# An encoder step on 8 cores: first loads reordered, rows 10 and 11 turned earlier, chunk 0's k and q placed among tile 6's outputs

## The chip, the cores and the metric

The kernel runs on all 8 cores of one Trainium2 chip. Every core computes one prompt stream (4096 frames of width 1024) and one sample stream (32 frames), with no exchange between cores. The metric is device microseconds of the slowest core, as a median of runs. A core has TensorE (PE, matmul), VectorE (DVE), ScalarE (ACT), GpSimd (POOL), SyncE (SP), and 16 DMA engines that all of its transfers share. TensorE's clock is granted at one of two levels, 1.2 or 2.4 GHz; the views show it as a share of full speed.

## The reference, cut to what matters

```
layer 0: h = rmsnorm(x); proj = h @ w_in -> u, q, k, v, g_pool, g_att
         pool = multi_scale_pool(u, windows 2/4/8/16) @ w_mix * scale
         att  = softmax(q k^T / 8 + bias(rel)) v   over the own 64-frame chunk and the 8 before
         y = [pool * silu(g_pool), att * silu(g_att)] @ w_out;  x = x + rmsnorm(y)
layer 1: h = rmsnorm(x); q, k, v, o, z, gates = h @ w_in
         mLSTM in chunks: h_t from C, n, m (matrix memory), then C, n, m updated
         y = (layernorm(h_t) * gain * sigmoid(o) * silu(z)) @ w_out;  x = x + rmsnorm(y)
```

Outputs are both streams after two layers and the new caches and states of both.

## The kernel before

The prompt is cut into 32 row blocks of 128 frames ("rows" 0 to 31) and 8 tiles of 4 rows. In layer 0, a row g is loaded (`ld`), squared and summed on ACT (`sq`), its factor taken on POOL, scaled to bf16 on ACT (`h`), and turned so that features lie on partitions: rows 0 to 7 by TensorE (`hTp`), later rows by a DMA transpose that SP issues (`hT`). Tile m's projections are items of about 1.7 us of TensorE time each: `V`, `k`, `u`, `q`, `gp`, `ga`. Layer 0 runs in rounds r = 0 to 7. Round r does the attention of tile r in 20 groups (head pair hp, band part j): `qk` (scores), an exp on ACT, a product with the bias table E4 on DVE, and one group later `pv` (value product); `norm` ends a head pair. Between `qk` and `pv` stand items of other work: the projections of tile r+1 and the output projections `out` of tile r-1. After an `out`, `y` and `post` on DVE scale it and add the residual, which was loaded by `xq`; then SP stores it to x1d. `xq` has two buffers: the load for row g waits until the store of row g-2 has landed.

Layer 1 works chunk by chunk (128 rows): `k`, `q`, `v`, `o`, `z`, `gate` projections, `S`, `ro` (read-out), `ln`, `hc`, `upd` (update of the memory Cf), `out`. Its weights come as bf16 from a copy in DRAM (`wl`) and are scaled by DVE in eight pieces (`ws`).

The order is written out once. `plan` makes one list of steps for both layers, and each of the five engines walks the same list and issues its own part of each step, so a step's place in the list fixes its place in every engine's in-order queue. `l1_order` is a generator whose steps are drawn into the list with `("second",)`. `round_items` gives the items of a round; a loop in `plan` hands them out to the groups by cost (`goal`). TensorE's results of items go round a ring of four PSUM banks, so an item waits until the item four before it has been read out.

Names that the change touches: `first`, `w0` (load of one layer 0 weight of 1024 KB in bf16 by POOL's queue), `wu` (its scaling on DVE), `consts` (SP's loads of mask and bias), `e4` (8 exps on ACT and, waiting for them, one product on DVE, which make E4), `prepare(n)` (`sq`, `h` of chunk n and the load of chunk n+2), `mend0` (the point in the list up to which layer 0's buffers must be done before `hT` of chunk 3 and the load of the v weights may go).

## Time and profile before

| | us |
|---|---|
| median of 3 runs | 1521.66 (1519.15 to 1523.16) |
| the profiled execution | 1519.95 |
| its longest core, core 3: span | 1518.4 |
| the other cores' spans | 1509.8 to 1515.3 |
| PE busy on core 3 | 1422.5 (94%) |
| DVE, ACT, POOL busy | 924.3, 826.9, 294.0 |
| mean granted clock, core 3 | 0.983 |

The views are of core 3. The profiled execution is 1.71 us under the median and 1.55 us over its own span. PE is busy in 94% of the span, so the span minus PE's busy time, 96 us, is all that PE waits, and the clock takes a little more. A group of instructions is named by line, engine, operation, and output<-inputs.

### The profile page before, as it was taken

How to read it: one execution, taken by the hardware profiler on the slowest of the kernel's cores; microseconds unless marked ns; L12 is line 12 of the kernel's file. 1: busy time of each engine (PE TensorE's matmuls, PEld its weight loads, DVE VectorE, ACT ScalarE, POOL GpSimd, SP SyncE). 2: the span in 40 equal slices, each digit the busy share in tenths (PEclk: the TensorE clock that was granted, in tenths of full speed). 3: DMA queues.
4: the chain of work that ended last, by engine and by line, in shares of the span. 5: the costliest groups of instructions: out<-in, count | busy, mean ns of one | idle time of the engine just before them, and what ended most of it. 6: DMA issues, size and time to landing. Idle time of an engine off the chain costs nothing.

```text
span 1518.4 us, 32371 instructions; the slowest of 8 cores (1509.8 to 1518.4 us)
## 1 busy us (share of the span) xinstructions
PE 1422.5 (94%) x10207; PEld 762.8 (50%) x10207; DVE 924.3 (61%) x2132; ACT 826.9 (54%) x1431; POOL 294.0 (19%) x551
## 2 busy tenths in 40 slices
PE   4999699999999999788999999999999999999995
PEld 2444244444444444344565656565655555554552
DVE  2456365655655556665666666657566666666664
ACT  4355365657565657455554645555556555454442
POOL 3133132414142303120111111111111111110101
PEclk9999899999999999898999999999999999999998
DMA  9937648494866567754544434352534233431223
GB/s 207 185 58 116 139 96 193 91 210 83 202 108 164 110 186 231 234 166 116 114 91 98 100 95 93 105 112 78 112 84 105 74 100 85 91 100 57 65 64 112
DMA packets 202296, 183.32 MB, mean 121 GB/s; under 512 B 156365, under 2 KB 167909, under 8 KB 201362
## 3 DMA queue, kind: packets, MB, share of 16 engines
q1 hardware_dynamic: 181986, 146.44, 37.8%
q0 software_dynamic: 20144, 34.81, 13.7%
q8 instruction: 87, 1.43, 0.4%
q14 instruction: 79, 0.65, 0.1%
HBM read 128.82 MB, written 50.79 MB: 118 GB/s over the span
## 4 chain that ended last, share of the span: by engine, by line
PE 80%; DMA 6%; DVE 4%; issue 4%; ACT 3%; POOL 2%; SPq 1%; DVEq 0%; ACTq 0%; POOLq 0%
PE pD L1750 29%; PE pD L876 13%; PE pD L1760 8%; PE pD L884 8%; PE pD L1729 5%; PE pD L891 4%; PE pS L939 3%; PE pN L1805 2%; DMA W<-h 2%; PE pN L953 2%; PE pS L1792 2%; DMA xr<-x1d 1%; DMA W<-w0in 1%; ACT ex L1119 1%; PE pD L1740 1%
## 5 line engine op out<-in xcount | busy, mean ns | idle before, releaser
L1750 PE MATMUL pD<-W,hTa 128*128 128x512 bf16 x1152 | 270.3, 384 | 6.3 <-DVE mixedT L1331 3.2
L1750 PE MATMUL pD<-W,hTb 128*128 128x512 bf16 (+1 forms) x960 | 222.6, 381 | 0.0
L876 PE MATMUL pD<-W 128*128 128x512 bf16 x896 | 207.5, 382 | 3.6 <-DVE W L1283 3.1
L1347 DVE TENSOR_TENSOR ex<-ex,E 128x512 bf16<-128x512 bf16 (+2 forms) x156 | 83.5, 536 | 163.2 <-ACT ex L1119 163.1
L1750 PEld LDWEIGHTS pD<-W,hTa 128*128 128x128 bf16 x1152 | 112.0, 99 | 130.3 <-issue 14.5
L1119 ACT ACTIVATE ex<-pS 128x1024 bf16<-128x1024 f32 (+3 forms) x156 | 154.2, 988 | 36.2 <-PE pS L939 33.6
L1750 PEld LDWEIGHTS pD<-W,hTb 128*128 128x128 bf16 (+1 forms) x960 | 91.7, 98 | 101.7 <-issue 3.8
L876 PEld LDWEIGHTS pD<-W 128*128 128x128 bf16 x896 | 84.1, 98 | 105.6 <-issue 15.6
L2132 DVE SCALAR_TENSOR_TENSOR Cf<-Cf,gsb,pN 128x257 f32<-128x257 f32 x256 | 112.2, 479 | 39.4 <-PE pN L1805 37.7
L884 PE MATMUL pD<-W 128*128 128x512 bf16 x480 | 115.2, 390 | 18.3 <-DMA W<-h 13.2
L2188 POOL TENSOR_TENSOR ln<-ln,nhalf 128x2 f32<-128x2 f32 (+1 forms) x66 | 47.0, 712 | 424.8 <-DVE ln L2110 424.8
L1946 ACT ACTIVATE junk<-pD 128x512 bf16<-128x512 f32 (+1 forms) x66 | 39.4, 596 | 161.9 <-PE pD L1760 160.7
L1760 PE MATMUL pD<-W,outT 128*128 128x512 bf16 (+1 forms) x528 | 126.1, 383 | 1.0 <-DMA outT<-outm 1.0
L891 PE MATMUL pD<-W,mixedT 128*128 128x512 bf16 x512 | 119.6, 382 | 0.0
L1925 ACT ACTIVATE Cb<-Cf,gsb 128x514 bf16<-128x514 f32 x128 | 85.4, 719 | 0.3 <-DVE Cf L2132 0.2
L1936 ACT ACTIVATE hc<-pS,ln 128x256 f32<-128x256 f32 (+1 forms) x132 | 67.0, 560 | 29.5 <-DVE ln L2116 29.5
L884 PEld LDWEIGHTS pD<-W 128*128 128x128 bf16 x480 | 44.7, 99 | 76.1 <-issue 30.3
L1847 ACT ACTIVATE ktok<-pD 128x512 bf16<-128x512 f32 (+1 forms) x66 | 39.1, 593 | 78.8 <-PE pD L1750 78.8
L1890 ACT ACTIVATE to<-pD 128x512 f32<-128x512 f32 (+1 forms) x66 | 39.4, 596 | 77.0 <-PE pD L1750 75.5
L1760 PEld LDWEIGHTS pD<-W,outT 128*128 128x128 bf16 (+1 forms) x528 | 51.5, 98 | 58.1 <-issue 4.2
L2059 DVE TENSOR_TENSOR wv<-pD,gsb 128x512 bf16<-128x512 f32 (+1 forms) x66 | 45.8, 694 | 56.5 <-PE pD L1750 56.1
L953 PEld LDWEIGHTS pN<-Vr,ex 128*128 128x128 bf16 x1200 | 56.4, 98 | 45.3 <-issue 13.7
(209 smaller groups left out, 2307.9 us busy)
## 6 DMA issues: line engine op xcount, KB each, us to landing
xq<-xp SPq DMA_DIRECT2D x32, 512.0 KB, 5.0
x1d<-xq SPq DMA_DIRECT2D x32, 512.0 KB, 4.8
xr<-x1d SPq DMA_DIRECT2D x32, 512.0 KB, 4.5
xq<-x1d SPq DMA_DIRECT2D x32, 512.0 KB, 4.8
yp<-xq SPq DMA_DIRECT2D x32, 512.0 KB, 2.6
xr<-xp SPq DMA_DIRECT2D x30, 512.0 KB, 6.4
w1b<-w1in POOLq DMA_DIRECT2D x48, 256.0 KB, 5.5
W<-w1b POOLq DMA_DIRECT2D x6, 2048.0 KB, 10.8
```

What stands on the lines that cost most here:

```text
L876: i = e.matmul(out=out, lhsT=w[:, kc, c * 128:(c + 1) * 128], rhs=rhs[:, kc, :], start=kc == 0, stop=kc == 7)
L884: i = e.matmul(out=bank(key)[0:nt, :], lhsT=lhs[:, kc, :], rhs=w[:, kc, :], start=kc == 0, stop=kc == 7)
L891: i = e.matmul(out=bank(key)[0:nt, :], lhsT=chunk(kc), rhs=W[:, 3, kc, hf * 512:(hf + 1) * 512], start=kc == 0, stop=kc == 7)
L953: t = e.matmul(out=pN[:, hh, i * 65:(i + 1) * 65], lhsT=ex[:, b, hh, i * 128:(i + 1) * 128], rhs=Vr[:, blk, 2 * hp + hh, :], start=j == 0 ...
L1119: e.activation(out=ex[:, b, :, c0:512], in_=pS[:, :, c0:512], func=AF.Exp, scale=0.125).then_inc(*S["a_exp"].tick(s[1:]))
L1347: e.tensor_tensor(out=x, in0=x, in1=t, op=ALU.mult).then_inc(*S["v_PT"].tick(s[1:]))
L1729: i = e.matmul(out=ring(s)[:, f4 * 128:f4 * 128 + nt], lhsT=w1("q")[:, kc, fc * 128:(fc + 1) * 128], rhs=hT1(c)[:, kc, 0:nt], start=kc == ...
L1750: i = e.matmul(out=ring(s)[0:nt, :], lhsT=hT1(c)[:, kc, 0:nt], rhs=w[:, kc, :], start=kc == 0, stop=kc == 7)
L1760: i = e.matmul(out=ring(s)[0:nt, :], lhsT=outT[:, kc, 0:nt], rhs=w[:, kc, :], start=kc == 0, stop=kc == 7)
L1925: e.activation(out=Cb[:, sl2(c), hh, :, :], in_=CF(c)[:, hh, :, :], func=AF.Copy, scale=gsb[:, par(tile_of(c)), k:k + 1]).then_inc(*S["a_C ...
L1936: i = e.activation(out=hc[0:nt, hh * 256:(hh + 1) * 256], in_=pS[0:nt, b, 0:256], func=AF.Identity, scale=ln[0:nt, 3, hh:hh + 1], bias=ln[ ...
L2132: e.scalar_tensor_tensor(out=CF(c)[:, hh, cc, :], in0=CF(c)[:, hh, cc, :], scalar=gsb[:, par(tile_of(c)), k:k + 1], in1=pN[:, cc, 0:257], ...
```

## The change

The diff has six edits. (1) At the start, the POOL-issued loads of the weights q, u, gp and ga move from behind rows 0 and 1 to behind the factors of rows 5 and 7; `sq` of a row goes ahead of `h` of the row before; `consts` goes behind row 8's load; `e4` goes from ahead of tile 0's four q items to behind them. (2) Row 10's `h`, load and transpose move to the end of round 0, and row 11's to behind round 1's second V item. (3) In rounds 2 to 6 `h` and the transpose of the tile's third row move behind the first half of the second `out`, the fourth row's behind the V item. (4) The loop may take more items ahead of a head pair's first `pv` until they cost 1.5. (5) In round 7, chunk 0's `k` and `q` items go between the outputs of tile 6 and of the mixes, `xq` of rows 28 and 29 ahead of `mend0`. (6) In layer 1 `prepare(4)`, `(5)` and `(6)` come 3, 6 and some 30 steps later.

```diff
@@ outs_of
-        ahead = [("call", ("xq", g))] if m == NMT - 1 else []
+        ahead = [("call", ("xq", g))] if m == NMT - 1 and j >= 2 else []
@@ round_items, r == 0
-            items += gp[1:2] + [("call", ("wo", 2), ("wo", 3))] + gp[2:] + [("call", ("sq", 11))]
+            items += gp[1:2] + [("call", ("wo", 2), ("wo", 3))] + gp[2:] + [("call", ("sq", 11), ("h", 10), ("ld", 12), ("hT", 10))]
@@ round_items, r == NMT - 1
-            outs[4:4] = [("call", ("xq", 4 * r - 2))]
-            outs[7:7] = [("call", ("xq", 4 * r - 1))]
-            line = items[:2] + go + items[2:] + [("call", ("wl", "o"), ("wl", "z"))] + outs + mixes + [("mend0",), ("call", ("wl", "v"))] + go + kq + kq + go + kq + kq
+            xqs = [[("call", ("xq", 4 * r - 2 + i))] for i in range(4)]
+            line = items[:2] + go + items[2:] + [("call", ("wl", "o"), ("wl", "z"))] + outs[:4] + go + kq + xqs[0] + outs[4:6] + kq + xqs[1] + outs[6:]
+            line += kq + mixes[:2] + xqs[2] + kq + mixes[2:] + xqs[3] + [("mend0",), ("call", ("wl", "v"))] + go
@@ round_items, other rounds
-            items += nxt["V"][:2] + [("out", "s", 0), ("out", "s", 1)]
+            items += nxt["V"][:2] + [("call", ("h", 11), ("ld", 13), ("hT", 11)), ("out", "s", 0), ("out", "s", 1)]
...
-        items.append(("call", ("h", g + 2), ("ld", g + 4), ("hT", g + 2)))
-        items += outs_of(r - 1, 1)
-        items.append(("call", ("h", g + 3), ("ld", g + 5), ("hT", g + 3)))
...
+            items += outs_of(r - 1, 1) + v[:half - 1] + [("call", ("xq", 4 * r - 2))] + v[half - 1:half]
+        else:
+            o = outs_of(r - 1, 1)
+            items += o[:1] + [("call", ("h", g + 2), ("ld", g + 4), ("hT", g + 2))] + o[1:] + v[:half - 1]
+            items += [("call", ("h", g + 3), ("ld", g + 5), ("hT", g + 3), ("xq", 4 * r - 2))] + v[half - 1:half]
@@ plan, start
     first(0, 2)
-    step("w0", "q")
-    step("w0", "u")
     first(1, 3)
     step("ld", 4)
     step("ld", 5)
-    step("w0", "gp")
-    step("w0", "ga")
...
-    first(2, 6)
+    step("sq", 2)
+    step("sq", 3)
+    step("h", 2)
+    step("ld", 6)
+    turned(2)
...
+    step("consts")
     step("sq", 7)
+    step("w0", "u")
+    step("w0", "gp")
+    step("w0", "ga")
     step("h", 7)
...
+    for c in range(4):
+        dense(("q", 0, c))
     step("e4")
     step("s_bias")
-    for c in range(4):
-        dense(("q", 0, c))
@@ plan, the loop over groups
-            while items and done < goal:
+            while items and (done < goal or beside < 1.5 and pending and pending[0][2] == 0):
@@ l1_order
-    prepare(4)
     put(("o", 0, 0))
     put(("z", 0, 0))
     put(("S", 0))
-    prepare(5)
+    prepare(4)
...
     put(("o", 0, 1))
+    prepare(5)
     put(("z", 0, 1))
...
-        if s[0] not in ("k", "S"):
+        if s[0] not in ("k", "S", "sq", "h", "ld"):
...
+    prepare(6)
```

Line numbers in the changed kernel are 9 or 10 higher from layer 0's build on. Three places show what moves.

ACT at the end of the start phase (kR holds keys, qT queries, E the bias table E4, W<-pD of 128x512 the pool branch's u). Before:

```order
L1038 CAST kR<-pD 128x512 [waits s_pe_bank] x4
L1063 ACTIVATE E<-xq,c_t 128x256 [waits s_v_e4,s_d_bias,s_a_h]
L1063 ACTIVATE E<-xq,c_t 128x256 x7
L1038 CAST qT<-pD 128x512 [waits s_pe_bank] x4
L1038 CAST W<-pD 128x128 [waits s_pe_bank]
```

The same place in the changed kernel:

```order
L1047 CAST kR<-pD 128x512 [waits s_pe_bank] x4
L1047 CAST qT<-pD 128x512 [waits s_pe_bank] x4
L1072 ACTIVATE E<-xq,c_t 128x256 [waits s_v_e4,s_d_bias,s_a_h]
L1072 ACTIVATE E<-xq,c_t 128x256 x7
L1047 CAST W<-pD 128x128 [waits s_pe_bank]
```

The eight exps went behind the four read-outs of q. On DVE nothing moved there; in the changed kernel its queue reads (`L1292` is the scaling of a weight, here u's and gp's):

```order
L1313 CAST E<-ysb 128x8x128 [waits s_d_mask,s_a_h]
L1313 CAST E<-ysb 128x8x128
L1315 TENSOR_TENSOR E<-E,ysb 128x8x128 [waits s_a_e4]
L1292 TENSOR_SCALAR W<-W,c_t 128x512 [waits s_v_e4,s_d_wu]
L1292 TENSOR_SCALAR W<-W,c_t 128x512 x7
```

SP at the end of layer 0, from the transpose of tile 7's head pair 0 on (L1593 is `xq`, L1597 the store to x1d, L2230 the transpose of layer 1's chunk 3). Before:

```order
L1564 DMA_TRANSPOSE mixedT<-att 128x4x128 [waits s_v_att,s_pe_out,s_d_aT1]
L1593 DMA xq<-xp 128x1024 [waits s_d_y1]
L1597 DMA x1d<-xq 128x1024 [waits s_v_res] x2
L1564 DMA_TRANSPOSE mixedT<-att 128x4x128 [waits s_v_att,s_d_aT0]
L2230 DMA_TRANSPOSE hTb<-h 128x8x128 [waits s_a_h,s_pe_bank,s_pe_S,s_a_bank,s_a_tanh,s_v_gate,s_v_pool,s_v_mix,s_g_sum,s_d_o0,s_d_o1,s_d_o2,s_d_o3,s_d_1h1]
```

The same place in the changed kernel:

```order
L1573 DMA_TRANSPOSE mixedT<-att 128x4x128 [waits s_v_att,s_pe_out,s_d_aT1]
L1602 DMA xq<-xp 128x1024 [waits s_d_y1]
L1606 DMA x1d<-xq 128x1024 [waits s_v_res]
L1573 DMA_TRANSPOSE mixedT<-att 128x4x128 [waits s_v_att,s_d_aT0]
L1606 DMA x1d<-xq 128x1024 [waits s_v_res]
L1602 DMA xq<-xp 128x1024 [waits s_d_y0]
L1602 DMA xq<-xp 128x1024 [waits s_d_y1]
L2239 DMA_TRANSPOSE hTb<-h 128x8x128 [waits s_a_h,s_pe_bank,s_pe_S,s_a_bank,s_a_tanh,s_v_gate,s_v_pool,s_v_mix,s_g_sum,s_d_o0,s_d_o1,s_d_o2,s_d_o3,s_d_1h1]
```

Two more `xq` loads, the second of which waits for the store just ahead of it, now stand before chunk 3's transpose.

ACT at the start of layer 1, from the last square of layer 0's outputs on (L1864 `sq`, L1871 `h`, L1890 the tanh of o and z, L1925 the copy of the memory). Before:

```order
L1864 ACTIVATE junk,ms<-xr 128x1024 [waits s_d_1x0,s_a_post]
L1871 ACTIVATE h<-xr,rs 128x1024 [waits s_g_rs,s_d_1h0]
L1890 ACTIVATE to<-pD 128x512 [waits s_pe_bank]
L1890 ACTIVATE tz<-pD 128x512 [waits s_pe_bank]
L1864 ACTIVATE junk,ms<-xr 128x1024 [waits s_d_1x1,s_a_sq]
L1871 ACTIVATE h<-xr,rs 128x1024 [waits s_g_rs,s_d_1h1]
L1925 ACTIVATE Cb<-Cf,gsb 128x514 [waits s_g_zero,s_v_m]
L1925 ACTIVATE Cb<-Cf,gsb 128x514 x3
L1890 ACTIVATE to<-pD 128x512 [waits s_pe_bank]
L1890 ACTIVATE tz<-pD 128x512 [waits s_pe_bank]
L1864 ACTIVATE junk,ms<-xr 128x1024 [waits s_d_1x0,s_a_sq]
L1871 ACTIVATE h<-xr,rs 128x1024 [waits s_g_rs,s_d_1h0]
```

The same place in the changed kernel:

```order
L1899 ACTIVATE to<-pD 128x512 [waits s_pe_bank]
L1899 ACTIVATE tz<-pD 128x512 [waits s_pe_bank]
L1873 ACTIVATE junk,ms<-xr 128x1024 [waits s_d_1x0,s_a_post]
L1880 ACTIVATE h<-xr,rs 128x1024 [waits s_g_rs,s_d_1h0]
L1934 ACTIVATE Cb<-Cf,gsb 128x514 [waits s_g_zero,s_v_m]
L1934 ACTIVATE Cb<-Cf,gsb 128x514 x3
L1899 ACTIVATE to<-pD 128x512 [waits s_pe_bank]
L1873 ACTIVATE junk,ms<-xr 128x1024 [waits s_d_1x1,s_a_sq]
L1880 ACTIVATE h<-xr,rs 128x1024 [waits s_g_rs,s_d_1h1]
L1899 ACTIVATE tz<-pD 128x512 [waits s_pe_bank]
```

Chunks 4 and 5 follow the tanhs instead of leading them, and chunk 6's pair has left this stretch.

## Rows read from the trace of the kernel before

**Rows 1.** Who PE waited for: total us, times, longest.

```profile
PE pD L884 <- DMA W<-h: 13.2, 2, 12.7
...
PE pS L939 <- ACT ex L1119: 10.2, 11, 1.5
```

**Rows 2.** Timeline 64 to 80 us: start, us, engine, group [idle before <-releaser].

```profile
65.67 3.30 ACT L1063 ACTIVATE E<-xq,c_t 128x256 bf16<-128x256 f32 x8
...
69.07 1.23 DVE L1306 TENSOR_TENSOR E<-E,ysb 128x1024 bf16<-128x1024 bf16 x1 [6.78 <-ACT E L1063]
...
70.47 6.39 DVE L1283 TENSOR_SCALAR W<-W,c_t 128x512 bf16<-128x512 bf16 x24 [0.18 <-DVE E L1306]
...
72.10 0.58 ACT L1038 CAST qT<-pD 128x512 bf16<-128x512 f32 x1 [1.14 <-PE pD L876]
...
72.92 7.07 PE L876 MATMUL pD<-W 128*128 128x512 bf16 x32
```

**Rows 3.** Timeline of the start phase: matmuls right after idle time.

```profile
20.17 3.57 PE L884 MATMUL pD<-W 128*128 128x512 bf16 x8 [5.10 <-DVE W L1283]
...
42.35 8.75 PE L876 MATMUL pD<-W 128*128 128x512 bf16 x32 [3.15 <-DVE W L1283]
```

**Rows 4.** DMA issues of 13.9, 14.4, 166.2, 168.5, 647.1 us: KB, us to landing.

```profile
xr<-xp SPq DMA_DIRECT2D x1, 512.0 KB, 7.6
...
W<-w0in POOLq DMA_DIRECT2D x1, 1024.0 KB, 55.2
...
W<-h SPq DMA_TRANSPOSE x1, 10.9
...
x1d<-xq SPq DMA_DIRECT2D x1, 512.0 KB, 9.9
...
hTb<-h SPq DMA_TRANSPOSE x1, 3.1
```

**Rows 5.** Timeline 164 to 184 us, the start of round 1.

```profile
166.18 2.21 SPq L1553 DMA_TRANSPOSE W<-h  x1
...
177.28 3.57 PE L884 MATMUL pD<-W 128*128 128x512 bf16 x8 [12.71 <-DMA W<-h]
...
180.65 2.96 PE L891 MATMUL pD<-W,mixedT 128*128 128x512 bf16 x8
```

**Rows 6.** Who waited for layer 0's DMA transposes (line 1553): us, times.

```profile
  ACT h L1074: 5.6, 4
```

**Rows 7.** Timeline 626 to 654 us, the end of layer 0.

```profile
626.18 1.98 SPq L1564 DMA_TRANSPOSE mixedT<-att  x1
...
631.72 0.58 PE L923 MATMUL pD<-pooledT,wmixb 128*128 128x512 bf16 x1 [2.49 <-DVE ysb L1250]
633.19 1.28 DVE L1258 SCALAR_TENSOR_TENSOR xq<-ysb,prs,xq 128x1024 f32<-128x1024 f32 x1 [1.62 <-DMA xq<-xp]
634.39 2.72 DVE L1331 SCALAR_TENSOR_TENSOR mixedT<-pD,c_t,gpT 128x512 bf16<-128x512 f32 x4
635.49 3.57 PE L1750 MATMUL pD<-W,hTa 128*128 128x512 bf16 x8 [3.19 <-DVE mixedT L1331]
...
651.08 0.41 PE L953 MATMUL pN<-Vr,ex 128*128 128x65 bf16 x8 [1.64 <-DVE ex L1347]
...
653.30 3.63 PE L1750 MATMUL pD<-W,hTa 128*128 128x512 bf16 x16
```

**Rows 8.** Timeline 678 to 703 us, the start of layer 1.

```profile
678.66 1.28 ACT L1890 ACT_TABLE_LOAD   x1
...
680.70 3.16 PE L1750 MATMUL pD<-W,hTa 128*128 128x512 bf16 x8 [2.18 <-ACT to L1890]
...
692.79 1.06 ACT L1864 ACTIVATE junk<-xr 128x1024 bf16<-128x1024 f32 x1 [4.05 <-DMA xr<-x1d]
...
696.62 0.37 PE L1805 MATMUL pN<-wv,ktok 128*128 128x257 bf16 x1 [4.11 <-DVE Cf L2132]
...
697.57 5.62 PE L1750 MATMUL pD<-W,hTa 128*128 128x512 bf16 x16
```

More of the change, by code:

```diff
@@ L275, in round_items @@
         items += outs_of(r - 1, 0)
+        v = nxt["V"]
+        half = len(v) // 2
         if r == 1:
             items.append(("call", ("xq", 1)))
-        items.append(("call", ("h", g + 2), ("ld", g + 4), ("hT", g + 2)))
-        items += outs_of(r - 1, 1)
-        items.append(("call", ("h", g + 3), ("ld", g + 5), ("hT", g + 3)))
-        v = nxt["V"]
-        half = len(v) // 2
-        items += v[:half - 1] + [("call", ("xq", 4 * r - 2))] + v[half - 1:half]
+            items += outs_of(r - 1, 1) + v[:half - 1] + [("call", ("xq", 4 * r - 2))] + v[half - 1:half]
[3 more added lines that the diff above has]
+            items += [("call", ("h", g + 3), ("ld", g + 5), ("hT", g + 3), ("xq", 4 * r - 2))] + v[half - 1:half]
         items += outs_of(r - 1, 2) + v[half:] + outs_of(r - 1, 3)
@@ L332, in plan @@
     dense(("V", 0, 0))
-    first(2, 6)
+    step("sq", 2)
[3 more added lines that the diff above has]
+    turned(2)
     dense(("V", 0, 1))
-    first(3, 7)
-    step("consts")
     step("sq", 4)
-    step("h", 4)
+    step("h", 3)
+    step("ld", 7)
+    turned(3)
     dense(("V", 0, 2))
     step("sq", 5)
+    step("w0", "q")
+    step("h", 4)
+    dense(("V", 0, 3))
     step("h", 5)
-    dense(("V", 0, 3))
     banks.ring(("s_hT",))
@@ L402, in plan @@
         spread = len(groups) + 1
+        beside = 0.0
         for n, (hp, j) in enumerate(groups):
@@ L412, in plan @@
                     pv(*pending.pop(0))
+                beside = 0.0
             goal = total * (n + 1) / spread + (1.6 if r + 1 == NMT else -0.2)
-            while items and done < goal:
+            while items and (done < goal or beside < 1.5 and pending and pending[0][2] == 0):
                 done += cost(items[0])
+                beside += cost(items[0])
                 dense(items.pop(0))
+            beside = 0.0
             if pending:
@@ L594, in l1_order @@
     yield
-    for s in (("k", 0, 0), ("k", 0, 1)):
+    for s in (("k", 0, 0), ("k", 0, 1), ("q", 0, 0), ("q", 0, 1)):
         put(s)
@@ L600, in l1_order @@
     yield
-    for s in (("q", 0, 0), ("q", 0, 1)):
-        put(s)
-        yield
     put(("start",))
```

## The prediction

> **What bounds the kernel now.** I read the busy times first: PE works in 94% of core 3's span, so the time is PE's work, its waits, and its clock. The table of PE's waits says where to look: one wait of 12.7 us for a DMA transpose, and 10.2 us in eleven waits for exps [rows 1]. The timeline around each edit then gives what ends there last. After idle time the matmuls of 512 columns run at the lower of the clock's two levels: 8 of them take 3.57 us instead of the 1.9 us of a full-speed group, and an item of 32 after 3.15 us of idle takes 8.75 us, where 7.07 is usual [rows 2, 3]. A stall therefore costs its length and 1.7 to 2.8 us on top.
>
> **Part 1, the start: a loss.** Order and trace together give a new stall. Before, ACT makes E4's exps from 65.67 on, while PE computes q; DVE's product follows at 69.07, the scaling of u's, gp's and ga's weights at 70.47, and PE starts u at 72.92, without idle time [rows 2]. So from the start of the exps to u's first matmul pass 7.25 us, in one chain: 3.30 exps, 1.23 product, some 2.2 for u's eight scalings (6.39 / 24 x 8 = 2.1), and handovers. In the changed kernel the exps stand behind q's last read-out, which begins at 72.10 and ends at 72.68, and DVE's queue still has the product ahead of u's scaling. The exps start at 72.6, u at 79.9. PE has nothing between the sample's small q item and u, so it idles 6.9 us, where before it idled 0. Nothing behind covers this: PE is busy without a break until round 0. The clock adds 2.0. Loss 8.9 us; bounds 0 (if the chain is not what releases u) and 9.7.
>
> The later weight loads themselves gain nothing that PE waits for: PE's two large waits here are for DVE's scaling of V (behind V's landing) and of k (behind the casts of V ahead of it in DVE's queue) [rows 3], and nothing is removed from either queue ahead of those. Row 3's square now stands ahead of row 2's `h`; its load lands at 13.9 + 7.6 = 21.5 [rows 4], so `h` of row 2 ends at 21.5 + 1.25 + 1.15 = 23.9, where V's first item lets PE go at about 23.5: its turning starts 0.4 us late. Loss 0.4, bounds 0 and 1. The Trainium skill, page "DMA: Bandwidth & Descriptors", section "Queues, rings and completion order", says that an engine takes turns between the queues that have work, a packet from each. By that rule a row shares with the POOL queue alike whether two weights or six are queued there, and its load does not land sooner; without it the 0.4 could be 0. Either way nothing of it reaches the 8.9.
>
> **Part 2, rows 10 and 11: the gain.** PE waits 12.71 us at V(2,2) for row 10's transpose, issued at 166.18 and landed 10.9 later [rows 4, 5]. Now it is issued at about 142.5, row 11's at about 154. Even at 10.9 us row 10's lands at 153.4 and row 11's at 165, before PE comes to V(2,2) at 177.28 - 12.71 = 164.6 and to V(2,3) some 7 us later. The wait goes, and with it the low clock: 3.57 and 2.96 instead of 1.9 each [rows 5], 2.7 us. Together 15.4. What is late next: `xq` of rows 1 to 3, which each wait for a store of two rows before. The stores took 9.9 us beside those transposes [rows 4]; I take 5 now. The chain from row 1's residual (issued 164.7, landed 170) through `post` (1.28), store 5, `xq` 5 puts row 3's `post` at about 183 on DVE, 3 us after PE's mix items want DVE. I charge 2.0; bounds 0 and 9. `h` of row 10 costs ACT 1.15 us ahead of an exp, whose user has two ga items (3.6 us) as cover: nothing. Gain 13.4.
>
> **Part 3, third and fourth rows in rounds 2 to 6.** ACT sat 5.6 us, in four waits, in `h` for the transpose two rows back, ahead of an exp that PE needs [rows 6]. PE's exp waits that follow from this, by the same view as rows 1 over 270 to 340, 340 to 410 and 410 to 480 us, are 0.4, 0.8 and 1.5 of its 10.2 [rows 1]. With `h` one group later the transpose has landed. Gain 2.2 (not all 2.7, since `h`, two squares and an exp now share one group). The V item ahead of the fourth row has no work on ACT or SP, so for these queues that move is none. Bounds -1 and 2.7.
>
> **Part 4, the rule for first value products.** In every round the groups ahead of a head pair's first `pv` hold an item of 1.73 already, so the rule adds none. Cost 0.
>
> **Part 5, the end of layer 0.** Before, PE waits 2.49 and 3.19 us at the mixes and at k, because DVE is held in row 27's `post` until its `xq` has landed; then the low clock, 3.57; a last wait of 1.64 stands before the final `pv` [rows 7]. With k and q spread over the groups these change place. The first k takes the place of an output, so all up to the product of head pair 1 stays. SP still holds head pair 1's transpose until row 27's `out` is done, with row 27's `xq` behind it. That transpose went out at 626.18 and DVE's `post` began 7.0 us later [rows 7]. Three items of 1.9 us and two `qk` and `pv` come ahead of the `out` now that came behind, less one output's: it ends 6.5 us later, and `post` begins at 639.7. Behind it on DVE: 1.28, two exp products, four mixed products of 0.68 (2.72 / 4), two pairs of weight pieces of 0.88. The last mixed product ends at 646. PE loses 1.8 waiting for the first of them and 0.7 for an exp. Chunk 3's transpose waits for the last one, and its `h` is late too, so it lands at 646.9 + 3.1 = 650.0 [rows 4]; the gate item on PE is ready for it at 646. It idles near 4 us, and k of chunk 1 starts at 650.4 instead of 653.30 [rows 7]: gain 2.9, less 1.9 for the low clock. Gain 1.0; bounds -7 and 5.
>
> **Part 6, prepare in layer 1.** Before, ACT has chunk 4's `h` and the table load of 1.28 ahead of the first tanh, so PE waits 2.18 us for a bank and then takes 3.16 instead of 1.9; POOL's first layernorm power stands behind chunk 6's factor, ACT's square of which began at 692.79 after 4.05 us of waiting for its load, and PE waits 4.11 us for the memory's update; then 5.62 instead of 3.6 [rows 8]. Two waits of 0.5 and two of 0.4 lie between. Sum 2.18 + 1.26 + 4.11 + 2.0 + 1.8 = 11.3. After the change the tanh follows PE directly, and no load stands ahead of the power. The chain read-out, layernorm (2.0), POOL (0.7), DVE stays, and leaves about 1.4. Gain 9.9; bounds 5 and 11.3. The chunks' transposes are needed by the gate item of tile 1, two chunks of 12.4 us away: no cost.
>
> **The sum.** -8.9 - 0.4 + 13.4 + 2.2 + 0 + 1.0 + 9.9 = 17.2. Against the profiled execution: 1519.95 - 17.2 = 1502.8. That execution is 1.7 under the median, so the forecast for the median is 1504.5 us.
>
> **Rivals.**
> (a) The E4 stall is not paid. For it: PE's item order is not changed there, and the bias might not be what releases u. Against: u's scaling waits behind the product in one queue, which the trace shows as a chain [rows 2]. Gives 1504.5 - 8.9 = 1495.6.
> (b) Round 1 only trades its wait: stores and `xq` stay as slow as 9.9, so that `post` of rows 1 to 3 holds DVE and PE waits up to 9 instead of 2. For it: the 9.9 [rows 4]. Against: the 9.9 was beside two transposes and two row loads that are gone from there. 7 more: 1511.5.
> (c) The end of layer 0 gives back: row 29's `xq`, now ahead of chunk 3's transpose, waits for row 27's store. If that takes 9.9 instead of 5 and the transpose 6 instead of 3.1 [rows 4], the gate item is 8 later: 1512.5.
> (d) Slower than before: the weight loads come late. u's weight is now issued at 41.5, behind k and q only. It must be landed by 77.4. Every us beyond 77.4 goes into PE's stall. To be 0.3% slower than 1521.7, 21.8 us are needed, a landing at 99, 58 us after issue. The longest in the trace took 55.2, with five weights ahead of it [rows 4]; with two ahead it should be half. The transfers' bytes are the same, so I hold this for remote.
> (e) That an edit does nothing: so for part 4, at no price.
>
> **Chances.** The forecast, with its own range of 1499 to 1509: 0.50. (a) 0.12, (b) 0.13, (c) 0.15, (d) 0.03, and 0.07 for (b) and (c) together or less of part 6, 1517 to 1522. The range takes in (a), (b) and (c) with a margin: 1494 to 1514. A measurement of this kernel tells about 0.3% (4.6 us) from no change. Faster by more than that, under 1517.1: the forecast, (a), (b), (c), and a bit of the rest, 0.92. Within 0.3%: 0.05. Slower: 0.03.
>
> **What would show it.** Right: an idle of about 7 us ahead of the first u matmul near 80 us, released by DVE's scaling, with E4's exps behind the last qT cast. V(2,2) without a wait for W<-h; `post` waits for xq between 170 and 185. No waits of ACT's `h` in rounds 3 to 5. Near 630 us no 2.49 and 3.19, but a wait of near 4 us inside the gate item. Between 670 and 700 us no wait of over 1 us. Wrong: no stall at u; a new wait of V for W<-w0in; or PE's waits for mixedT and xq as long as before.

## The result, and the profile after

| | before | changed |
|---|---|---|
| median of 8 runs each | 1519.27 us | 1530.8 us |
| ratio, with its 95% interval | | 1.0079 (1.0047 to 1.0112) |
| profiled execution | 1519.95 us | 1526.34 us |
| slowest core in it, span | core 3, 1518.4 | core 7, 1524.8 |
| median core in it, span | 1513.7 | 1516.4 |

The change makes the kernel 0.8% slower; the forecast was 1.1% faster (1504.5 against 1521.66). (Any program on all 8 cores has some executions in which a die's clock is lowered; ratios leave them out, and medians of few runs may hold one.)

The two traces show different cores, so I read the same marks on all eight cores of both and took the median of each mark: the first `qk`, the first exp of each round, the gate item of chunk 0, its part for chunk 3's rows, the first product of q and k in layer 1, and the gate item of the next tile. Each line is the difference of two neighbouring medians. (From the first `qk` to the first exp pass 0.7 us in both kernels, which no line holds.) "Median core" below means these medians.

| stretch | before | changed | difference |
|---|---|---|---|
| start to the first `qk` | 93.6 | 104.2 | +10.6 |
| round 0 | 45.7 | 46.7 | +1.0 |
| round 1 | 88.2 | 75.5 | -12.7 |
| rounds 2 to 6 | 361.6 | 365.6 | +4.0 |
| round 7 to the gate item | 57.2 | 48.6 | -8.6 |
| gate item to its part for chunk 3 | 1.4 | 14.6 | +13.2 |
| to the first q k product | 22.8 | 24.9 | +2.1 |
| to the gate item of tile 1 | 60.6 | 55.5 | -5.1 |
| rest | 781.9 | 780.1 | -1.8 |

These sum to +2.7 on the median core. The slowest core adds 3.7: it lies 8.4 us above the median now (1524.8 - 1516.4), and lay 4.7 above before. Together 6.4, the difference of the profiled executions. The profiled one is the fastest of the eight of the changed kernel, though: the two medians differ by 11.5 us. The other executions have no trace, but the span of every core is known. Over those that the ratios count, the median core's span is 1517.7 us on average in the changed kernel, against 1513.4 before, and the slowest core lies 12.4 us above it, against 5.2. So there are two things to explain: why a forecast gain of 17.2 became a loss of 2.7 to 4.3 on the median core, and why the cores spread, which is the larger part of the loss.

PE's waits in the changed kernel, core 7: line, releaser, total us, times, longest. These answer to [rows 1].

```profile
engine line waited for: us in total, times, longest us
PE pD L925 <- ACT h L1083: 14.3, 3, 10.8
PE pD L1749 <- DMA hTb<-h: 12.1, 1, 12.1
PE pN L1814 <- DVE Cf L2141: 10.6, 20, 1.9
PE pD L885 <- DVE W L1292: 10.5, 2, 7.0
PE pD L1759 <- DVE tz L2077: 7.8, 1, 7.8
PE pS L948 <- ACT ex L1128: 6.5, 7, 1.3
```

The 12.7 us for row 10's transpose is gone. Three waits are new: 12.1 for chunk 3's transpose, 7.0 for the scaling of u's weights, and 7.8 for `tz`, where it was 0.5.

The start, the timeline of the same core. It answers to [rows 2].

```profile
72.77 0.58 ACT L1047 CAST qT<-pD 128x512 bf16<-128x512 f32 x1 [1.14 <-PE pD L885]
...
74.24 0.95 PE L885 MATMUL pD<-hTs,W 128*128 128x32 bf16 x32
74.49 0.58 ACT L1047 CAST qT<-pD 128x512 bf16<-128x512 f32 x1 [1.14 <-PE pD L885]
74.97 3.30 ACT L1072 ACTIVATE E<-xq,c_t 128x256 bf16<-128x256 f32 x8
...
78.37 1.23 DVE L1315 TENSOR_TENSOR E<-E,ysb 128x1024 bf16<-128x1024 bf16 x1 [13.69 <-ACT E L1072]
79.77 4.55 DVE L1292 TENSOR_SCALAR W<-W,c_t 128x512 bf16<-128x512 bf16 x17 [0.18 <-DVE E L1315]
...
82.22 2.29 PE L885 MATMUL pD<-W 128*128 128x512 bf16 x5 [7.03 <-DVE W L1292]
```

The chain is as forecast, one engine behind the other: 82.22 - 74.97 = 7.25 us from the exps to u. The idle of 7.03 us is ahead of it.

The end of layer 0, same core: SP's and POOL's queues, DVE's last mixed products, then PE. It answers to [rows 7].

```profile
639.64 3.17 SPq L1602 DMA_DIRECT2D xq<-xp  x2
643.89 1.22 SPq L2239 DMA_TRANSPOSE hTb<-h  x1
645.16 0.67 SPq L2226 DMA_DIRECT2D xr<-x1d  x1
645.99 1.25 SPq L1573 DMA_TRANSPOSE mixedT<-att  x1
...
644.35 0.64 POOL L1521 DMA_DIRECT2D W<-w1b  x1 [10.46 <-DVE mixedT L1340]
...
642.10 1.40 DVE L1340 SCALAR_TENSOR_TENSOR mixedT<-pD,c_t,gpT 128x512 bf16<-128x512 f32 x2
...
641.87 1.51 PE L1749 MATMUL pD<-hTa,Wg 128*36 128x128 bf16 x24
655.49 1.01 PE L1749 MATMUL pD<-hTb,Wg 128*36 128x128 bf16 x8 [12.10 <-DMA hTb<-h]
656.43 5.56 PE L1759 MATMUL pD<-W,hTa 128*128 128x512 bf16 x16
```

And what was issued from 643 to 650 us there: KB, us to landing. It answers to the last row of [rows 4].

```profile
W<-w1b POOLq DMA_DIRECT2D x1, 2048.0 KB, 13.8
xr<-x1d SPq DMA_DIRECT2D x1, 512.0 KB, 13.4
hTb<-h SPq DMA_TRANSPOSE x1, 11.5
```

PE comes to the gate item early, and finds chunk 3's transpose only just issued. `mend0` holds both that transpose and v's weight load of 2 MB, and the last mixed product, which ends at 643.50, releases both: 643.89 and 644.35. Before, v's load went out 8.8 to 9.2 us ahead of the transpose on every core. The transpose then took 3.0 to 3.9 us; now it takes 7.4 to 18.3 (7.4, 7.5, 7.6, 7.7, 11.5, 13.0, 13.7, 18.3).

The start of layer 1: DVE, then PE. It answers to [rows 8].

```profile
691.37 1.28 DVE L1267 SCALAR_TENSOR_TENSOR xq<-ysb,prs,xq 128x1024 f32<-128x1024 f32 x1 [8.41 <-DMA xq<-xp]
...
694.67 5.21 PE L1759 MATMUL pD<-W,hTa 128*128 128x512 bf16 x16 [7.83 <-DVE tz L2077]
...
704.95 0.27 PE L1814 MATMUL pN<-wv,ktok 128*128 128x257 bf16 x1 [0.61 <-DVE Cf L2141]
```

The waits of 2.18 and 4.11 us are gone. In their place DVE stands 8.41 us in row 31's `post` for `xq`, and PE waits behind it. On cores 0, 1, 4, 5 and 6 that PE wait is 2.1 to 3.3 us, on cores 2 and 3 it is 1.6 and 1.8. This is what makes core 7 the slowest in this execution: from the first product of q and k to the gate item of tile 1 it takes 62.4 us, 6.9 more than the median core, while its transpose landed after 11.5 us, sooner than those of cores 0, 3 and 4.

### The profile page after: what moved, and what is told of

Read it like the earlier page. It is cut to its first block, busy times and chain, and to the rows that moved or that the text cites. A ratio compares the mean times of both kernels' runs of the same rounds, so it can differ in the third digit from the quotient of the medians.

```text
span 1524.8 us, 32365 instructions; the slowest of 8 cores (1506.5 to 1524.8 us)
## 1 busy us (share of the span) xinstructions
PE 1420.7 (93%) x10207; PEld 762.2 (50%) x10207; DVE 924.8 (61%) x2132; ACT 825.9 (54%) x1431; POOL 288.7 (19%) x551
## 4 chain that ended last, share of the span: by engine, by line
PE 77%; DMA 8%; DVE 5%; issue 4%; ACT 3%; SPq 1%; POOL 1%; DVEq 0%; ACTq 0%; POOLq 0%
PE pD L1759 29%; PE pD L885 14%; PE pD L1769 7%; PE pD L893 6%; PE pD L900 4%; PE pD L1738 4%; DMA x1d<-xq 2%; PE pS L948 2%; PE pN L1814 2%; PE pS L1801 2%; PE pN L962 2%; DMA xq<-xp 2%; DMA W<-h 1%; PE pD L1749 1%; PE pD L1791 1%
## 5 line engine op out<-in xcount | busy, mean ns | idle before, releaser
L1759 PEld LDWEIGHTS pD<-W,hTa 128*128 128x128 bf16 x1152 | 111.7, 98 | 131.1 <-issue 14.6
L885 PEld LDWEIGHTS pD<-W 128*128 128x128 bf16 x896 | 84.7, 99 | 116.1 <-issue 27.6
L900 PEld LDWEIGHTS pD<-W,mixedT 128*128 128x128 bf16 x512 | 46.7, 98 | 61.4 <-issue 10.6
## 6 DMA issues: line engine op xcount, KB each, us to landing
W<-w1b POOLq DMA_DIRECT2D x6, 2048.0 KB, 10.9
```

The source lines that it names most:

```text
L885: i = e.matmul(out=out, lhsT=w[:, kc, c * 128:(c + 1) * 128], rhs=rhs[:, kc, :], start=kc == 0, stop=kc == 7)
L900: i = e.matmul(out=bank(key)[0:nt, :], lhsT=chunk(kc), rhs=W[:, 3, kc, hf * 512:(hf + 1) * 512], start=kc == 0, stop=kc == 7)
L1759: i = e.matmul(out=ring(s)[0:nt, :], lhsT=hT1(c)[:, kc, 0:nt], rhs=w[:, kc, :], start=kc == 0, stop=kc == 7)
```

## The experiments

Theory A: the start's loss is the E4 chain, and the end's loss is made by the new order there; the effects add. The rivals: the weights come late (start); the end is slow whatever its order, or takes back what is gained ahead of it.

### E4 ahead of q again (`e4_ahead`)

```diff
+    step("e4")
+    step("s_bias")
     for c in range(4):
         dense(("q", 0, c))
-    step("e4")
-    step("s_bias")
```

> The changed kernel with one thing put back: E4's exps and the bias stand ahead of q again, as before. Theory A (the stall at u is the chain exps, product, u's scaling, as forecast): the 7.0 us wait ahead of u's first matmul goes, round 0 starts 8.9 us earlier than in the changed kernel (median of the cores 104.2, so 95.3), and the time falls from 1530.8 by about 9, to 1522. Theory B (u waits for its own late weight load, which E4's place doesn't change): the wait stays over 4 us and the time stays within 4 of 1530.8.

The ratio to before is 1.0041 (1.0019 to 1.0063), median 1525.8 us. The first `qk` on the median core comes at 94.7, 9.5 earlier than in the changed kernel, where all eight cores idle 7.0 to 7.4 us ahead of u. Now PE comes to u without a pause (core 0, timeline):

```profile
71.17 0.95 PE L885 MATMUL pD<-hTs,W 128*128 128x32 bf16 x32
72.25 7.07 PE L885 MATMUL pD<-W 128*128 128x512 bf16 x32
79.15 0.95 PE L885 MATMUL pD<-hTs,W 128*128 128x32 bf16 x32
```

The weights still load late here, so their lateness cost nothing: theory B for the start falls. The time gained 5 us and not 9. The end of layer 0 took the rest on some cores: the transpose took 22.4, 25.3 and 27.3 us on cores 0, 2 and 4, 15.4 on core 5, and 7.7 to 8.6 on the other four. Cores 0, 2 and 4 are the slowest three (1521.8 to 1524.3 us; the others 1500.3 to 1507.1). PE's waits on core 4:

```profile
PE pD L1749 <- DMA hTb<-h: 27.9, 1, 27.9
```

### The whole start as before (`start_before`)

The block of `plan` from the first loads to the scaling of u's weights is that of the kernel before. In short:

```diff
     first(0, 2)
+    step("w0", "q")
+    step("w0", "u")
     first(1, 3)
...
+    step("w0", "gp")
+    step("w0", "ga")
...
+    first(2, 6)
...
+    first(3, 7)
```

> The changed kernel with its whole start put back to the order before, loads, squares, h and E4. The rest is the changed kernel. Theory A: round 0 starts at 93.6 as before (10.6 earlier), and of these 10.6 the order of the first loads and squares makes 1.6 and E4's place 9; time 1530.8 - 10.6 = 1520. Theory B (the early part is absorbed: DMA-bound transposes or stores further on set the time anyway): round 0 starts earlier but round 1 or the end of layer 0 gets longer by as much, time 1526 or more.

1.0011 (0.9989 to 1.0033), median 1524.3 us. The first `qk` is at 93.1. So of the 10.6 us at the start, 9.5 are E4's place and about 1 to 1.6 the order of loads and squares. Round 1 takes 78.1 us here and 75.9 in `e4_ahead`, with the new loads; whether that 2.2 comes of the loads is taken up with the last two kernels. The time moved by 0.7% and is still no better than before; that the end of layer 0 is what holds it there is for the next run to show.

### The end of layer 0 as before (`end0_before`)

```diff
-            line = ... + outs[:4] + go + kq + xqs[0] + outs[4:6] + kq + xqs[1] + outs[6:]
-            line += kq + mixes[:2] + xqs[2] + kq + mixes[2:] + xqs[3] + [("mend0",), ("call", ("wl", "v"))] + go
+            line = ... + outs + mixes + [("mend0",), ("call", ("wl", "v"))] + go + kq + kq + go + kq + kq
```

> The changed kernel with the end of layer 0 put back: k and q of chunk 0 behind the mixes, xq of rows 26 to 29 where they were. Start and the rest as changed. Theory A (the 13 us wait of the gate item for chunk 3's transpose is made by the new order there): the wait for hTb falls from 8 to 19 us on the cores to under 1, the two waits of 2 to 3 us for mixedT come back, from round 7's first exp to qT,kT of chunk 0 pass 81.4 us on the median core, as before, and not 88.2; time 1530.8 - 7 - what the slowest core lost above the median (some 3 us) = 1521. Theory B (the transpose is slow because the kernel reaches this place at another moment, whatever the order): the wait for hTb stays over 5 us, time 1526 or more.

0.9994 (0.9976 to 1.0012), median 1520.9 us. The wait for hTb is gone on all cores, and the wait for mixedT is back at 2.9 to 3.7 us (cores 0, 2 and 4). From round 7's first exp to the first q k product pass 81.2 us. The spans lie between 1502.4 and 1512.9, so the slowest core is 7 us above the median. Over all executions counted, the median core's span falls from 1517.7 to 1509.7 us, and the slowest core's distance to it from 12.4 to 7.7. Theory A holds here. Rounds 2 to 6 take 360.7 us in this trace, although the third and fourth rows are late in it too.

### Start and end as before (`start_end0_before`)

Both of the edits above at once.

> The changed kernel with both its start and its end of layer 0 put back; rows 10 and 11, the third and fourth rows, and layer 1's chunks 4 to 6 stay changed. Theory A (effects add up): round 1 keeps its gain of 12.7, rounds 2 to 6 their loss of about 3, layer 1's gain of 5 to 9 shows between chunk 0 and the gate of tile 1; time 1519.3 - 12.7 + 3 + 1 - 6 = 1504.6 +- 4, faster than both kernels. Theory B (the gains of parts 2 and 6 are given back at the end of layer 0, where stores and transposes bind): 1513 or more.

0.9938 (0.991 to 0.9965), median 1508.4 us: faster than both kernels, and within the 4 us that the expectation allowed. But the forecast of 1504.6 was too good in rounds 1 to 6. Round 1 takes 78.0, not 75.5, and rounds 2 to 6 take 364.9, where 361.6 was before. PE's waits on core 0 show for what. These four all lie in rounds 2 to 6:

```profile
PE pD L890 <- DMA W<-h: 6.3, 4, 2.8
```

### Third and fourth rows as before too (`p3_before`)

```diff
-            items += o[:1] + [("call", ("h", g + 2), ("ld", g + 4), ("hT", g + 2))] + o[1:] + v[:half - 1]
-            items += [("call", ("h", g + 3), ("ld", g + 5), ("hT", g + 3), ("xq", 4 * r - 2))] + v[half - 1:half]
+            items += [("call", ("h", g + 2), ("ld", g + 4), ("hT", g + 2))] + o
+            items += [("call", ("h", g + 3), ("ld", g + 5), ("hT", g + 3))] + v[:half - 1]
+            items += [("call", ("xq", 4 * r - 2))] + v[half - 1:half]
```

> The kernel with start and end of layer 0 as before, and with the third and fourth rows of rounds 2 to 6 put back too. Left of the change are rows 10 and 11 and layer 1's chunks 4 to 6. Theory P (moving those rows later costs: V waits 0.5 to 2.8 us for their transposes in rounds 2 to 6, seen as PE's waits for W<-h): rounds 2 to 6 take 361.6 us on the median core as in the kernel before, not 364.9, and the time is 1508.4 - 3 = 1505. Theory F (the forecast: the move gains 2.2): 1510.6.

0.9916 (0.9898 to 0.9934), median 1508.5 us. Rounds 2 to 6 take 361.4 us, 3.5 less, as theory P says, but the time is not the 1505 that it forecast: the median is that of `start_end0_before`, 1508.4, and the two intervals overlap. PE's waits on core 1 from 219 to 590 us, first with the rows late, then with them as before:

```profile
PE pD L890 <- DMA W<-h: 3.6, 2, 2.2
PE pN L959 <- DVE att L1226: 3.2, 4, 1.1
```

```profile
PE pN L960 <- DVE att L1227: 3.2, 4, 1.1
...
PE pD L891 <- DMA W<-h: 0.7, 1, 0.7
```

The move took ACT's waits away and gave V one. Over all the traces of this document, rounds 2 to 6 take 364.3 us on average in the eleven kernels with these rows late (88 cores), and 361.4 in the six with them as before (48 cores); single kernels with them late lie between 360.7 and 366.7. In round 2 of the changed kernel, core 7, the last of the four transposes went out at 248.32 us beside row loads and took 9.2 us to land, and V came for it 1.32 us too early:

```profile
257.73 1.89 PE L893 MATMUL pD<-W 128*128 128x512 bf16 x8 [1.32 <-DMA W<-h]
```

### Rows 10 and 11 alone (`rows_10_11_only`)

As `p3_before`, with `prepare(4)`, `(5)` and `(6)` where they were before (among other lines):

```diff
     put(("g4", 0))
     yield
+    prepare(4)
     put(("o", 0, 0))
     put(("z", 0, 0))
     put(("S", 0))
-    prepare(4)
+    prepare(5)
```

> The kernel before with one part of the change alone: rows 10 and 11 turned at the end of round 0 and in round 1. Forecast's term: round 1 shorter by 13.4; measured in the changed kernel 12.7. Theory A (parts add): round 1 takes 75 to 78 us on the median core and not 88.2, the time is 1520.5 - 11 = 1509 to 1511, and against the kernel with layer 1's chunks put later as well, part 6 is then worth only 1 to 3 us of time. Theory B (part 6 is worth its forecast 9.9 us or the 5 to 6 of the cores' table): this kernel takes 1513 or more, as the other took 0.9916 of before.

Besides rows 10 and 11 this kernel still has part 4's rule. It changes nothing here: on core 3, PE's groups from 95 to 585 us stand in the same order as before.

Two executions count (1509.45 and 1509.47 us), too few for an interval. Its profile gives what is wanted. Round 0 takes 46.7 us, +1.0 as in every kernel with this part. The mark moves there, not PE's work: row 10's `h`, 1.14 us on ACT, now stands just ahead of round 1's first exp, and on core 3 PE's groups stay level with those before up to V(2,2). Round 1 takes 78.1, rounds 2 to 6 361.7. V(2,2) and the mix item behind it cost 15.3 us less than before on core 3, against 15.4 forecast; then DVE's `post` waits 3.80, 2.21 and 2.21 us for `xq`, and PE waits behind it and runs at the low clock:

```profile
182.67 3.49 PE L882 MATMUL pD<-W 128*128 128x512 bf16 x8 [2.07 <-DVE ysb L1256]
```

From the first q k product to the gate item of tile 1 it takes 60.6 us, as before; the kernel with part 6 takes 55.8. So part 6 is worth 4.8 on the median core. In time nothing of it is told apart: 1509.5 us twice here, and 1503.6, 1510.8 and 1510.9 in `best`, the kernel with part 6, measured alongside. Part 2 gives 9.1 with the start as before, and 11.7 in the changed kernel.

### Why the transpose is slow: v's load, or `xq`

All three start from `start_before`. First, v's load is held until the transpose has landed (`v_after_hT3`):

```diff
                         elif what == "v":
                             mended0(q)
+                            q.wait_ge(*S1["d_1h1"].at("l1", 3))
```

> The changed kernel with the start as before, and the 2 MB load of v's layer 1 weights made to wait until chunk 3's transpose has landed. In the kernel with the start as before the gate item waited 6.6 to 21 us for that transpose on the cores. Theory W (the two start together, released by the same last mixed product, and share the DMA engines): the wait falls to 4 to 5 us on every core, of which most is the row's h; v's load lands some 6 us later, so DVE's first v piece may hold DVE up to 4 us; time 1524.3 - 5 to -8 = 1516 to 1519. Theory X (the two 512 KB loads of xq issued just ahead of it in the same queue are what the transpose waits for): the wait stays at 7 to 20 us and the time within 3 of 1524.

Then `xq` of rows 28 and 29 goes behind the transpose (`xq_late`):

```diff
-            line += kq + mixes[:2] + xqs[2] + kq + mixes[2:] + xqs[3] + [("mend0",), ("call", ("wl", "v"))] + go
+            line += kq + mixes[:2] + kq + mixes[2:] + [("mend0",), ("call", ("wl", "v"))] + go + xqs[2] + xqs[3]
```

> The changed kernel with the start as before, and xq of rows 28 and 29 moved behind chunk 3's transpose on SP's queue. Theory X (xq ahead of the transpose): issue of the transpose 2.0 to 2.6 us earlier and landing after 3 to 4 us, the gate item's wait 3 to 5 us on every core, time 1516 or less. Theory W (v's weight load): the wait changes by less than 3 us, time 1521 to 1527; xq of row 28 may come later to the first post of the last tile.

Both together (`v_and_xq_late`):

> The changed kernel with the start as before and both moves: v's weight load after chunk 3's transpose has landed, xq of rows 28 and 29 behind it on SP. Theory W+X (each holds part): the transpose lands in 3 to 4 us on every core, the gate item waits 2 to 4 us, the cores' spans lie within 10 us of each other, time 1512 or less. Theory N (the transpose is slow for a reason that neither touches, such as the stores or other cores' traffic): wait still over 7 us on some cores, time 1518 or more.

| order | transpose, 8 cores, us | v's load, us | ratio to before |
|---|---|---|---|
| start_before | 6.6 to 20.8 | 10.7 to 23.1 | 1.0011 (0.9989 to 1.0033) |
| v's load held | 3.8 to 5.3 | 8.9 to 18.4 | 1.0031 (0.9994 to 1.0068) |
| `xq` of rows 28 and 29 behind | 6.1 to 7.9 | 10.3 to 12.1 | 0.9973 (0.9951 to 0.9995) |
| both | 3.0 to 3.2 | 15.1 to 25.4 | 1.0069 (1.0043 to 1.0096) |

For the transpose, both have a part. With v's load beside it, it takes 6 to 8 us instead of 3; the landings of over 11 us come only with `xq` ahead as well. Yet holding the load does not help the time, which I had expected to fall by 5 to 8 us: the load is late instead. On core 1, DVE's waits from 630 to 700 us:

```profile
DVE W L1980 <- DMA W<-w1b: 9.8, 1, 9.8
```

and PE waits for DVE 6.54 us, and then takes 6.43 us, at a granted clock of 0.55, for 16 matmuls that take 3.6 at the clock's upper level:

```profile
651.97 6.43 PE L894 MATMUL pD<-W,mixedT 128*128 128x512 bf16 x16 [6.54 <-DVE ysb L1253]
```

With both moves, two `xq`, the load and head pair 3's transpose all start within 2 us of each other, and the long landings are those of the load and of that transpose (core 2, issues of 643 to 650 us):

```profile
W<-w1b POOLq DMA_DIRECT2D x1, 2048.0 KB, 25.4
xq<-xp SPq DMA_DIRECT2D x1, 512.0 KB, 14.2
mixedT<-att SPq DMA_TRANSPOSE x1, 26.0
```

### Is a late load of v slow by itself (`v_late_end0`)

The wait of `v_after_hT3`, added to `p3_before`.

> The kernel with start, end of layer 0 and the third and fourth rows as before, and v's 2 MB weight load held until chunk 3's transpose has landed: 14 to 15 us later than there, without the changed kernel's order. Theory C (a 2 MB load and transposes slow each other when they run side by side, in either order of issue; before, the load was away 9 us ahead of the transposes): the load lands 13 to 25 us after its issue and not 8, DVE's v pieces or k's transposes come late, and the time is 5 to 20 us above the same kernel without it. Theory D (only the transpose is the victim, and only in the changed order): the load lands in 8 to 11 us and the time is within 3 us.

0.9965 (0.9949 to 0.9982), against 0.9916 without it: some 6 to 7 us of time (medians 1514.1 and 1508.5). The load lands after 8.9 to 9.7 us, so theory C is wrong in its landing and D right, while D's price (within 3 us) is wrong: from the gate item's part for chunk 3 to the first q k product it takes 27.9 us and not 24.0. A late load costs about 4 us on the median core by its place alone. Its landing of 15.1 to 25.4 us in `v_and_xq_late` does not come of the late place alone, but of what else is in flight there.

### The long landings

`tail_again` is `start_before` unchanged. The other two each move one row load in it. The profiled executions took 1523.4, 1513.7 and 1534.2 us:

```diff
 row29_late
-            line += ... mixes[:2] + xqs[2] + kq + mixes[2:] + xqs[3] + [("mend0",), ...] + go
+            line += ... mixes[:2] + xqs[2] + kq + mixes[2:] + [("mend0",), ...] + go + xqs[3]
 ld5_late
     put(("h", 3))
-    put(("ld", 5))
     ...
     put(("kT", 1))
+    put(("ld", 5))
```

> The kernel start_before once more, for eight more cores of the same order. In three profiles with this order 11 of 24 cores had chunk 3's transpose land after 11 us or more (up to 27), the others after 6.6 to 8.6. Expected if it is chance on each core: 2 to 6 of the 8 cores over 11 us. If it hangs on the chip or on one execution: none or all.

> As start_before, with xq of row 29 alone moved behind chunk 3's transpose; row 28's stays ahead. Theory F (long landings need a row load that is still in flight when the transposes and v's weight load start): row 28's load was issued some 5 us ahead and has landed, so all eight cores land in 6 to 9 us as in xq_late, and the transpose is issued up to 2 us earlier. Theory G (what matters is the number of loads in the queue ahead, or the stores): at least 2 cores stay over 11 us.

> As start_before, with layer 1's load of row 5 moved from between the two transposes (hTb of chunk 3, mixedT of head pair 3) to behind k's transposes; both xq stay ahead. Theory H (a row load issued between the transposes makes the long landings): all cores 6 to 9 us for chunk 3's transpose, and mixedT's lands under 11. Theory F (the loads ahead do it): 2 or more cores over 11 us, as without the move.

These three are read by the landings on their eight cores. The same order again: 7.3, 9.4, 13.0, 16.5, 18.1, 18.3, 18.4 and 24.8 us, six of eight over 11. PE's waits on its core 1, then on its core 3:

```profile
core 1 of [0, 1, 2, 3, 4, 5, 6, 7], span 1521.9 us
...
PE pD L1743 <- DMA hTb<-h: 25.4, 1, 25.4
...
core 3 of [0, 1, 2, 3, 4, 5, 6, 7], span 1501.4 us
...
PE pD L1743 <- DMA hTb<-h: 8.0, 1, 8.0
```

With row 29's `xq` alone behind the transpose all eight land after 6.8 to 8.7 us. With the load of layer 1's row 5 moved instead, three cores have 24.1, 30.0 and 30.7. So theory H falls. Over all profiles, with row 29's `xq` ahead and v's load beside it, 20 of 40 cores land after over 11 us; with row 29's `xq` behind, none of 24 (on 8 of them v's load is held too); with v's load alone held, none of 8. So it takes both row 29's `xq` ahead and v's load beside it.

Theory F's reason for this is not shown. It took row 28's load as landed; in `row29_late` it goes out 4.2 us ahead of the transpose and lands 4.6 to 6.6 us after its issue, so a row load was still in flight on all eight cores there, for its last 0.4 to 2.4 us. And moving row 29's load also leaves one load ahead instead of two, so that theory G, the number of loads ahead, is not excluded; no run has row 29's load ahead and row 28's behind. Nor is it known why one core has it and the next has not: on all 40 cores row 29's load went out 1.1 to 1.6 us ahead, and on core 4 of `e4_ahead`, where the transpose took 27.3 us, that load landed after only 4.2.

What the two kinds look like in one execution (the kernel with E4 ahead, DMA of core 2 from 629 to 654 us, then of core 1 from 634 to 660):

```profile
DMA packets 1863, 3.12 MB, mean 125 GB/s; under 512 B 1527, under 2 KB 1527, under 8 KB 1751
...
q1 hardware_dynamic: 1739, 1.28, 94.5%
q0 software_dynamic: 124, 1.84, 40.1%
...
W<-w1b POOLq DMA_DIRECT2D x1, 2048.0 KB, 28.2
...
DMA packets 4344, 4.78 MB, mean 184 GB/s; under 512 B 3790, under 2 KB 3790, under 8 KB 4214
...
q1 hardware_dynamic: 4198, 2.65, 42.1%
...
W<-w1b POOLq DMA_DIRECT2D x1, 2048.0 KB, 11.2
```

The last number of a queue's line is the time that its packets took, summed, as a share of 16 engines' time. It is not a busy share of the engines: on core 2 SP's queue (q1) and POOL's (q0) together have 134.6%, so their packets overlap in time. On core 2 the packets of SP's queue move 1.28 MB at 94.5%, on core 1 they move 2.65 MB at 42.1%. A packet of that queue so took 0.945 x 16 x 25 / 1739 = 0.22 us on average, against 0.421 x 16 x 26 / 4198 = 0.04. What holds a packet up is not shown.

### The version that beats both

`best` is `p3_before` in more rounds: of the change, rows 10 and 11, part 6, and part 4's rule without effect are left. `new_loads_best` has the new order of first loads besides, with E4 ahead of q.

> The same kernel as p3_before, measured in more rounds: rows 10 and 11 early and layer 1's chunks 4 to 6 later, all else as before. Expected ratio to before 0.9916, interval 0.990 to 0.993, faster than both kernels.

> As best, and with the changed kernel's order of first loads, squares and h, but E4 ahead of q as before. Theory S (the order of the loads costs 1.1 us before round 0 and gives back 2.3 in round 1, as the table of round starts showed in two kernels): about 1 us faster than best, ratio 0.991. Theory L (it only costs): 1 us slower than best. Nearer than 2 us nothing is told apart.

0.9926 (0.9899 to 0.9952) and 0.9926 (0.9911 to 0.9942): both some 11 us faster than before, and not told apart. The order of the first loads is worth nothing that can be measured: round 1 takes 77.8 us with the new loads here and 78.0 without, so the 2.2 seen between `start_before` and `e4_ahead` did not come again. Nor does any of this beat rows 10 and 11 alone (1509.5 us twice) by an amount that these runs tell apart.

## Why the prediction was wrong, step by step

The prediction was wrong in sign: 1504.5 with a range of 1494 to 1514, and 0.92 for faster, against 1530.8.

**Part 1: right in its main term.** The E4 stall was forecast at 8.9. On the median core the sample's small q item, ahead of u, comes 1.6 us later than before, and the first `qk`, behind it, 10.6: that is 9.0 between them, and `e4_ahead` gave 9.5. The early order was put at 0.4 with an upper bound of 1; it measured 1.0 to 1.6. Rivals (a) and (d) did not happen.

**Part 2: right in its main term, its charge too small.** 13.4 forecast; 12.7 less the 1.0 in round 0 is 11.7, and in `rows_10_11_only` it is 9.1. V(2,2) has no wait. The `xq` waits came as said, some 10 us later than said (DVE 3.09, 2.75 and 1.24 us between 180 and 196), and PE waited 0.5 to 2.1 behind them. The term that was mis-sized is "I charge 2.0": of the 15.3 us won on core 3 of `rows_10_11_only`, 6.1 are gone again by 248 us, mostly in waits behind `post` (0.71 and 2.07), the low clock after them (3.49 instead of 1.9), and two waits for exps (1.01 and 0.27).

**Part 3: the gain did not come.** The step that failed is "With `h` one group later the transpose has landed. Gain 2.2". It is true of the transpose two rows back, for which ACT had waited, and ACT's waits are gone. It is not true of the row's own transpose, which goes out later by the same step and has V behind it on PE. I priced the engine that was relieved and not the consumer of what was delayed, though the 10.9 us of [rows 4] stood there for its landing. Measured in the traces: a loss of 4.0 in the changed kernel's and 3.5 between `start_end0_before` and `p3_before`, but none in that of `end0_before` (360.7 us), and 2.9 on average over all. In the kernel's time no effect is told apart.

**Part 4: right.** The rule adds nothing; PE's order of groups in rounds 0 to 6 of `rows_10_11_only`, which has it, is the one before.

**Part 5: wrong, and the largest miss.** Forecast +1.0, measured -6.7 on the median core (-8.6 + 13.2 + 2.1; that is a loss of 6.7), and the spread of the cores on top. Taking this part back alone gave 8.0 us on the median core and 4.7 of spread over all executions. Up to the gate item the new order did more than was forecast. What failed is "so it lands at 646.9 + 3.1 = 650.0". The 3.1 is the transpose's landing with little else in flight; in the new order it goes out 2 us or less after row 29's `xq` and 0.5 us ahead of v's 2 MB load, since one `mend0` releases both. I did not ask what else that moment releases. It measured 7.4 to 18.3, and the wait was 8.1 to 18.9 instead of 4. With both neighbours moved away (`v_and_xq_late`) the 3.1 is back on every core (3.0 to 3.2). Rival (c) had the place and the kind, but took 6 us for the transpose and named only the store as its cause.

The Trainium skill, page "DMA: Bandwidth & Descriptors", section "Queues, rings and completion order", says that an engine takes turns between the queues that have work. By that rule a load on POOL's queue beside the transpose would about double its 3.1 us, to an estimated 6.2. The traces come near it on the cores that land early: 6.1 to 7.9 us in `xq_late`, and 7.4 to 7.7 on four cores of the changed kernel. The 11.5 to 30.7 of others lie far beyond it.

**Part 6: half of it.** The steps are right as far as they go: 2.18 and 4.11 are gone. The step that failed is "leaves about 1.4". A wait for `tz` took their place: DVE is held in row 31's `post` by its `xq`, 4.67 us before, 8.41 on core 7 now, 4.08 on core 3 of `best`. Before, PE was itself late by then and lost only 0.49 to it. On core 3 of `best` PE waits 3.51 us there and then takes 5.30, at a granted clock of 0.68, instead of 3.6 (the other cores of `best` wait 1.7 to 2.9 us, and core 4, its slowest, 8.9):

```profile
675.53 5.30 PE L1757 MATMUL pD<-W,hTa 128*128 128x512 bf16 x16 [3.51 <-DVE tz L2075]
```

That is 5.2 of the 9.9; this core's stretch from the first q k product to the gate item of tile 1 fell from 61.3 to 57.1, by 4.2. On the median core 4.8 were gained.

**The sum.** On the median core the misses are -1.3 (start), -1.7 (part 2), -6.2 (part 3), -7.7 (part 5), and -3.0 (part 6 and the rest: 5.1 + 1.8 against 9.9). That is the 19.9 us between +17.2 and -2.7. The step that no term had is the last one: time is that of the slowest of eight cores, and a transfer whose landing is 7 us on one core and 18 on the next raises the slowest more than the median. Over the executions that the ratios count (before: those of the rounds with the four kernels below the changed one; in the other rounds its median core is at 1512.8 and 1515.2):

| kernel | executions | median core's span, mean | slowest core above it, mean |
|---|---|---|---|
| before | 21 | 1513.4 | 5.2 |
| changed | 7 | 1517.7 | 12.4 |
| `e4_ahead` | 9 | 1509.2 | 14.8 |
| `start_before` | 9 | 1506.9 | 13.3 |
| `end0_before` | 7 | 1509.7 | 7.7 |
| `start_end0_before` | 9 | 1500.2 | 8.2 |
| `p3_before` and `best`, one kernel | 7 | 1499.7 | 7.1 |

The three kernels with the new end of layer 0 and nothing moved in it have 12 to 15 us there, those with the old end 7 to 8. In the traces of the five executions with that order (40 cores), a core's span above its execution's median goes with its wait for the transpose (correlation 0.78). In the changed kernel's own trace it does so least, as core 7 is slow by its `xq` instead. Why even the kernels with the old end spread by 7 to 8 and not by 5.2 is open.

## What to carry to other kernels

When a step is moved later, price its consumer with the landing that the same transfer has among its new neighbours, not with the best one in the trace. Where one event releases several transfers, they go out together: list what else waits for it, above all large loads. And read a landing on all cores: where every core must finish, what counts is its longest, and a row load, a 2 MB load and a transpose issued within 2 us of each other are what spread it here. Last, check a gain on the median core against the time: part 6 has 4.8 us of the first and nothing measurable of the second.
